# Order of the recurrent mixer's small operations: first exponentials, roots, decays and scans set behind the later units' evictions, taps, sigmoids and weight splits

## What was changed

Only the order in which three engines take their operations is changed; no operation is added or left out, and TensorE's order stays. ScalarE does the seeds of units 5 to 7, the sigmoids of units 2 and 3 and a weight split ahead of the first exponentials. VectorE does the evictions and taps of units 5 to 7 and a weight split ahead of the first decays. GpSimd does the products and low parts of units 2 to 6 ahead of the first `rooted`.

```diff
@@ ScalarE, odd() @@
                 hi_of_rec(3)
                 seed(4)
                 gates_of(1)
+                seed(5)
+                gates_of(2)
                 hi_of_rec(4)
+                seed(6)
+                split_w(ogate)
+                gates_of(3)
+                hi_of_rec(5)
+                seed(7)
                 exps((0, 1))
-                seed(5)
+                hi_of_rec(6)
                 roots((0, 1))
-                split_w(ogate)
-                hi_of_rec(5)
-                seed(6)
-                gates_of(2)
-                gates_of(3)
-                seed(7)
+                split_w(ogate + 1)
+                hi_of_rec(7)
                 exps((2, 3))
-                hi_of_rec(6)
-                hi_of_rec(7)
                 roots((2, 3))
-                split_w(ogate + 1)
                 gates_of(4)
@@ VectorE, odd() @@
                 conv(3)
                 evict(5)
                 conv(4)
-                decay(0)
-                decay(1)
                 evict(6)
-                scan(0)
-                split_w(ogate)
                 conv(5)
                 evict(7)
                 conv(6)
+                split_w(ogate)
                 conv(7)
+                decay(0)
+                decay(1)
+                split_w(ogate + 1)
+                scan(0)
                 scan(1)
                 gate_in(0)
                 decay(2)
                 decay(3)
-                split_w(ogate + 1)
                 scan(2)
@@ GpSimd, odd() @@
                 gated(0)
                 gated(1)
                 lo_of_rec(4)
+                gated(2)
+                gated(3)
+                lo_of_rec(5)
+                lo_of_rec(6)
                 rooted(0)
                 rooted(1)
                 decayed(0)
                 decayed(1)
-                lo_of_rec(5)
-                gated(2)
-                gated(3)
-                lo_of_rec(6)
+                lo_of_rec(7)
                 rooted(2)
                 rooted(3)
-                lo_of_rec(7)
                 decayed(2)
```

## The computation

```python
def _recurrent_mixer(h, w_in, conv_w, conv_b, ga_w, ga_b, gx_w, gx_b, lam, w_out):
    u = h @ w_in
    gate = jax.nn.gelu(u[..., :LRU_WIDTH])
    rec = _causal_depthwise_conv(u[..., LRU_WIDTH:], conv_w, conv_b)
    rec = _rg_lru(rec, ga_w, ga_b, gx_w, gx_b, lam)
    return (gate * rec) @ w_out

def _rg_lru(x, ga_w, ga_b, gx_w, gx_b, lam):
    xh = x.reshape(bsz, seq, LRU_HEADS, LRU_BLOCK)
    r = jax.nn.sigmoid(jnp.einsum("bshi,hij->bshj", xh, ga_w).reshape(bsz, seq, width) + ga_b)
    i = jax.nn.sigmoid(jnp.einsum("bshi,hij->bshj", xh, gx_w).reshape(bsz, seq, width) + gx_b)
    log_a = RG_LRU_C * r.astype(jnp.float32) * jax.nn.log_sigmoid(lam.astype(jnp.float32))
    a = jnp.exp(log_a)
    bx = jnp.sqrt(-jnp.expm1(2.0 * log_a)) * (i * x).astype(jnp.float32)
    ...
    _, hs = lax.associative_scan(combine, (a, bx), axis=1)
```

## Baseline

| | value |
|---|---|
| median of 3 | 3118.82 us (3114.85 to 3119.89) |
| profiled execution | 3117.3 us, its span 3115.5 us |
| mean granted TensorE clock | 0.986 |
| busy over the span | PE 96%, DVE 52%, ACT 38%, POOL 17% |
| the mixer up to its output product | about 2575 to 2700 us of the span |
| PE idle ahead of the gate products of unit 4, in that stretch | 13.4 us |
| table loads on ACT in it for sigmoid, exponential and root | 12, of 1.28 us each |
| split of a weight tile in it, ACT and then DVE | 1.90 us and 2.58 us (means) |
| three taps of a unit on DVE | 2.3 to 4.6 us |

### One profiled run, no edit

One profiled execution on the slowest core, in us unless ns is written; L12 is line 12 of the kernel. 1 busy time (PEld: TensorE's weight loads), 2 busy tenths in 40 slices (PEclk: granted clock), 3 DMA queues, 4 the chain that ended last, 5 costly groups with the idle time before them and its releaser, 6 DMA issues.

```text
span 3115.5 us, 37246 instructions
## 1 busy us (share of the span) xinstructions
PE 3005.3 (96%) x13608; PEld 2461.2 (79%) x13608; DVE 1604.5 (52%) x1838; ACT 1195.4 (38%) x1589; POOL 531.6 (17%) x517
## 2 busy tenths in 40 slices
PE   7999999979999999999999889999999998999997
PEld 6888877768788888788888578888888886788886
DVE  6665376588566635643337743333434336843323
ACT  5553243368555424422232442222322225632221
POOL 1111110235311112211110211110111103511100
PEclk9999999989999999999999999999999999999998
DMA  4222232100122233222232012223322232222222
GB/s 162 96 103 82 99 134 73 65 1 1 68 94 94 82 101 99 104 94 94 84 115 87 14 68 98 103 78 102 105 94 94 86 103 81 95 95 94 90 93 73
DMA packets 47163, 272.64 MB, mean 88 GB/s; under 512 B 5936, under 2 KB 7776, under 8 KB 24800
## 3 DMA queue, kind: packets, MB, share of 16 engines
q1 hardware_dynamic: 47072, 271.42, 25.1%
HBM read 269.29 MB, written 2.11 MB: 87 GB/s over the span
## 4 chain that ended last, share of the span: by engine, by line
PE 85%; DVE 9%; ACT 3%; issue 2%; POOL 1%; DMA 1%; SPq 0%; POOLq 0%; DVEq 0%; ACTq 0%
PE bank L483 27%; PE bank L485 26%; PE bank L484 26%; DVE w_lo L1624 1%; PE bank L781 1%; DVE cy L2148 1%; ACT probs L1345 1%; PE bank L693 0%; DVE rs L1630 0%; PE bank L797 0%; PE bank L796 0%; DVE rc L2321 0%; DVE x L1641 0%; POOL r_lo L2588 0%; PE bank L765 0%
## 5 line engine op out<-in xcount | busy, mean ns | idle before, releaser
L483 PE MATMUL bank<-h_hi,w_hi 128*128 128x512 f32 x2448 | 960.7, 392 | 11.7 <-DVE h_lo L1636 3.8
L485 PE MATMUL bank<-h_hi,w_lo 128*128 128x512 f32 x2448 | 953.8, 390 | 0.0
L484 PE MATMUL bank<-h_lo,w_hi 128*128 128x512 f32 x2448 | 953.7, 390 | 0.0
L1624 DVE TENSOR_TENSOR w_lo<-w_raw,w_hi 128x2048 fp32r<-128x2048 f32 (+2 forms) x282 | 576.6, 2045 | 540.2 <-ACT w_hi L1067 539.5
L1067 ACT ACTIVATE w_hi<-w_raw 128x2048 fp32r<-128x2048 f32 (+2 forms) x282 | 474.8, 1684 | 338.8 <-PE bank L485 310.3
L483 PEld LDWEIGHTS bank<-h_hi,w_hi 128*128 128x128 f32 x2448 | 459.8, 188 | 117.0 <-issue 6.4
L484 PEld LDWEIGHTS bank<-h_lo,w_hi 128*128 128x128 f32 x2448 | 459.9, 188 | 97.7 <-issue 2.6
L485 PEld LDWEIGHTS bank<-h_hi,w_lo 128*128 128x128 f32 x2448 | 459.6, 188 | 96.5
L483 PE MATMUL bank<-act_hi,w_hi 128*128 128x512 f32 x1056 | 411.7, 390 | 7.3 <-DVE hid L1753 4.7
L485 PE MATMUL bank<-act_hi,w_lo 128*128 128x512 f32 x1056 | 410.9, 389 | 0.0
L484 PE MATMUL bank<-act_lo,w_hi 128*128 128x512 f32 x1056 | 410.8, 389 | 0.0
(11 more groups left out here) (356 smaller groups left out, 3240.5 us busy)
## 6 DMA issues: line engine op xcount, KB each, us to landing
w_raw<-in_w_up SPq DMA_DIRECT2D x132, 1024.0 KB, 4.9
w_raw<-in_w_down SPq DMA_DIRECT2D x96, 704.0 KB, 4.0
w_raw<-in_w_wout SPq DMA_DIRECT2D x12, 1024.0 KB, 4.9
w_raw<-in_w_ple SPq DMA_DIRECT2D x16, 640.0 KB, 3.9
w_raw<-in_w_ein SPq DMA_DIRECT2D x6, 1024.0 KB, 4.9
w_raw<-in_w_kproj SPq DMA_DIRECT2D x4, 1024.0 KB, 4.9
w_raw<-in_w_qproj SPq DMA_DIRECT2D x4, 1024.0 KB, 4.9
w_raw<-in_w_ogate SPq DMA_DIRECT2D x4, 1024.0 KB, 4.8
```

The source lines that it names most:

```text
L483: pe.matmul(out, wh, mh, start=first, stop=False)
L484: pe.matmul(out, wh, ml, start=False, stop=False)
L485: return pe.matmul(out, wl, mh, start=False, stop=final)
L1624: dve.tensor_tensor(w_lo[j % 2][:, 0:n], w_raw[j % 2][:, 0:n], w_hi[j % 2][:, 0:n].bitcast(F32), ALU.subtract).then_inc(w_lo_done, 1)
```

## Forecast, written ahead of the run

The prediction took VectorE to set the mixer's end, with ScalarE beside it. A gain of 9 us at most, less about 1 us for slowed operations and low clock, gave 3118.8 - 8 = 3110.8 us, range 3107 to 3115.5.

## Timing with the edit

Run time stayed within half a per cent, down by 0.17%.

| | before | after |
|---|---|---|
| median, 16 runs each | 3117.89 us (3114.85 to 3119.89) | 3112.3 us (3110.13 to 3113.03) |
| ratio | | 0.9983, 95% interval 0.9975 to 0.999 |
| profiled execution, its span | 3117.3 us, 3115.5 us | 3112.41 us, 3110.6 us |
| mean granted TensorE clock | 0.986 | 0.987 |

The kernel is faster by 5.6 us, 0.18%. The interval of the ratio spans gains of about 3 to 8 us.

The account below looks back on a forecast made before the run.

Parts of the forecast that it names:

- VectorE and not TensorE sets the end: End of the mixer: VectorE, busy 9.8 and 9.9 of 10 us, sets it, so only its earlier lost idle time counts.
- VectorE's 7.23 us in front of its first decays: VectorE's wait for the roots ahead of its first decays in the mixer, 7.23 us, was forecast to go.
- some 2 to 5 us of smaller waits: VectorE's smaller waits ahead of the stretch where it is full: some 2 to 5 us forecast to go.
- a new stall of 3.5 us at the eviction of unit 7: New VectorE wait at the eviction of unit 7, 3.5 us, forecast to give part of the gain back.
- its walk through VectorE's queue: With the durations of before, the third gate-branch split, at 2659.89 us before, was put near 2650.5.
- ScalarE's chain: ScalarE's sequence in the mixer, forecast to allow about 9 us of gain at the third gate-branch split.
- A new TensorE wait of about 4 us at the first gate-branch unit: TensorE waits for the first gate-branch tile's split, which VectorE reaches after unit 6's taps; end put at 2628.5, about 4 us.
- A second one of about 2 us at the gate products of unit 6: TensorE stall at unit 6's products, about 2 us: their bank waits for sigmoids behind two pairs of exponentials and roots.
- About 1 us for VectorE operations slowed beside GpSimd and for the low clock: Deduction of about 1 us from the mixer's gain, for VectorE operations slowed beside GpSimd and low clock after new stalls.

## Afterwards

### Why the prediction was right, and which of its steps were off

The main cause: VectorE sets the end of the recurrent mixer, and the new order takes idle time out of its queue ahead of the stretch in which it is full. From the end of the taps of unit 4 to the third gate-branch weight split, VectorE's idle time fell from 13.24 to 4.74 us while its 27 operations grew from 31.14 to 33.38 us: 8.50 - 2.24 = 6.26 us. The mixer as a whole, between the reciprocals ahead of and behind it, went from 162.73 to 155.75 us, and the median of the whole kernel from 3117.89 to 3112.3 us. No run moved VectorE's operations alone, so how the gain divides among the parts of the change beyond the line named below is not measured.

- **That VectorE and not TensorE sets the end: right.** With 12 more matmuls (2.7 us) on TensorE the mixer took 0.05 us more; with 2.84 us more of VectorE work it took 2.90 us more. TensorE's 13.4 us of wait was what caught the eye in the profile, yet ending it alone, by moving only the sigmoids of unit 2 ahead of the first exponentials, shortened the mixer by 1.69 us, since VectorE still stood 7.24 us in front of its first decays.
- **That VectorE's 7.23 us in front of its first decays go, with some 2 to 5 us of smaller waits, and a new stall of 3.5 us at the eviction of unit 7 gives part back: right in kind, and near in size.** The smaller waits that went were 5.4 us; the new stalls were 2.92 us at unit 7 and 1.20 us at unit 6, which the forecast had not named. VectorE's idle time fell by 8.50 us in all. The forecast's own terms add up to 5.7 to 8.7 us; its walk through VectorE's queue had the third gate-branch split 9.4 us earlier (2659.89 - 2650.5), cut to 9 for ScalarE's chain. The two do not agree, and the sum went by the larger.
- **A new TensorE wait of about 4 us at the first gate-branch unit: right**, 3.86 us. **A second one of about 2 us at the gate products of unit 6: wrong.** TensorE reached them at 2644.8 us, after its stall and a restart at low clock, when the sigmoid that frees the bank, which ran from 2643.9 to 2644.6 us, had just ended; it lost under 0.1 us there. That this forecast missed had no price for the end, since TensorE had time to spare.
- **About 1 us for VectorE operations slowed beside GpSimd and for the low clock: too small.** This is the term that was mis-sized. Between the taps of unit 4 and the third gate-branch split VectorE's operations grew by 2.24 us: the first two decays took 3.48 us in the kernel after and 2.37 in the kernel before, the scans behind them 2.13 us each against 1.62 and 1.22. With most of GpSimd's products for the first four units left out, the same VectorE operations took 4.2 us less and the mixer 2.59 us less. The forecast had walked through the queue with the durations of before, for operations that the new order sets differently beside GpSimd's. The mixer's gain was forecast as 9 - 1 = 8 us; it was 8.50 - 2.24 + 0.64 + 0.08 = 6.98 us, where the 0.64 us come from the stretch behind the third split, in which nothing had been forecast to change.
- **The time:** 3110.8 us was forecast with a range of 3107 to 3115.5, and 3112.3 measured. Most of the chances were on faster by over 0.2%, and the measured gain is 0.18%, just below. The time came out 1.5 us above the forecast, but the gain fell 2.4 us short of it (8 forecast, 5.6 measured): the forecast started from 3118.8 us, the median of three executions, and that of sixteen is 3117.89, so 0.9 us of the closeness is luck. Of the 2.4 us, 1.0 is the mixer's shortfall: the mis-sized term cost 1.2 us and the idle time won was 0.5 less than forecast, against the 0.7 us gained elsewhere in it. The other 1.4 is the difference between a gain of 7.0 us in the two profiled executions and 5.6 in the medians. The medians do not resolve it: the interval of their ratio, 3 to 8 us, holds both. Stretches ahead of the mixer that are the same in all kernels differ between executions: the reciprocal ahead of the mixer starts between 2579.7 and 2584.0 us in the six traces.

The Trainium skill, in the page "SBUF — State Buffer", section "Who interferes with whom", says that a VectorE instruction with two SBUF inputs contends with a GpSimd instruction that reads SBUF, and one with at most one SBUF input, outside the 2-port modes, does not. This case's traces agree: with two SBUF inputs, a scan took 2.13 us beside GpSimd's products and 1.23 with most of them left out, and two decays 3.48 and 1.28 us, while the evictions, with one input in PSUM, took 0.66 to 0.69 us in both kernels and in that run.

### What to carry to other kernels

A long wait of the busiest engine is not the price of that wait: look behind it for the engine that is full up to the end of the stage, and count only the idle time that this engine loses. When an order is changed to fill such a gap, the durations of the moved operations are not those of before; take them from rows where they stand beside the same neighbours, and give the rest a range. Here two decays took 1.28, 2.37 or 3.48 us. A slack is found cheaply by putting a known amount of work on one engine and seeing whether the time takes it up.

### What the runs showed of the hardware that was not expected

TensorE's clock also fell after waits much shorter than the 13.45 us of before. After the 3.86 us wait, the first matmuls of the kernel after start 0.43 us apart, as they do in the kernel before where the granted clock is 0.50 (1.2 GHz); with the clock at 1.00 (2.4 GHz) they start 0.23 us apart. The rows are the first one, a slow one and one after the rise:

```profile
2630.71 0.72 PE L483 MATMUL bank<-h_hi,w_hi 128*128 128x512 f32 x1 [3.86 <-DVE w_lo L1624]
2632.08 0.63 PE L483 MATMUL bank<-h_hi,w_hi 128*128 128x512 f32 x1
...
2635.16 0.39 PE L483 MATMUL bank<-h_hi,w_hi 128*128 128x512 f32 x1
```

The granted clock of 2680 to 2690 us, which holds the 3.52 us wait ahead of the output product, is 0.83, where the same slice of before, with 1.39 us of wait there, has 1.00. That second drop had no price: with the 12 more matmuls the wait was 0.83 us, the slice had 1.00, and the mixer took the same time. Nor did the first, as far as the trace shows: behind it VectorE never waits for TensorE before the output product.

The price of standing beside GpSimd was larger than expected and uneven: two decays took 1.28, 2.37 or 3.48 us, and a 128x2048 weight split 2.29, 2.70 or 3.38 us. What GpSimd ran does not decide it alone: the pairs of 2.37 and of 3.48 us stood beside the same two GpSimd products. In the kernel before, the first decay started at 2622.74 us, 0.04 ahead of the first product (2622.78), and took 0.69 us, and the second took 1.76. In the kernel after, the first decay started at 2633.72 us, 0.23 behind the first product (2633.49), and both decays took 1.78. So which of the two starts first goes with the difference; no run changed that alone.
